# GLA chunk states as 64-column tiles, squares on ScalarE or VectorE, and a replanned order in a hybrid decoder layer

**Profiler page.** One profiled execution on the slowest core, in us unless ns is written; L12 is line 12 of the kernel. 1 busy time (PEld: TensorE's weight loads), 2 busy tenths in 40 slices (PEclk: granted clock), 3 DMA queues, 4 the chain that ended last, 5 costly groups with the idle time before them and its releaser, 6 DMA issues.

```text
span 1299.9 us, 27691 instructions; the slowest of 8 cores (1288.0 to 1299.9 us)
## 1 busy us (share of the span) xinstructions
PE 1224.1 (94%) x9511; PEld 658.3 (51%) x9511; DVE 762.1 (59%) x2242; ACT 733.9 (56%) x1046; POOL 236.2 (18%) x338
## 2 busy tenths in 40 slices
PE   4998899999989999999999999999999999999996
PEld 2444455444544555555555555555555555555542
DVE  4689787655684537753477434674336654345744
ACT  2455655445543457545675556765668657676522
POOL 1244331000221002220123100222001121010200
PEclk9999899999999999999999999999999999999999
DMA  8894877752877629554375433754329444122462
GB/s 248 245 268 148 212 213 212 227 190 89 257 206 214 222 98 244 186 143 151 110 203 186 128 131 116 186 178 115 104 92 272 140 141 139 66 98 78 145 222 103
DMA packets 122945, 218.53 MB, mean 168 GB/s; under 512 B 73776, under 2 KB 82480, under 8 KB 109232
## 3 DMA queue, kind: packets, MB, share of 16 engines
q1 hardware_dynamic: 122800, 216.68, 55.5%
HBM read 167.89 MB, written 32.51 MB: 154 GB/s over the span
## 4 chain that ended last, share of the span: by engine, by line
PE 81%; DMA 6%; DVE 6%; issue 4%; SPq 2%; ACT 1%; POOL 1%; DVEq 0%; POOLq 0%; ACTq 0%
PE ps_pg L529 57%; PE ps_acc L529 14%; PE ps_qk L948 8%; DMA sb_KT<-w_in 4%; PE ps_qk L529 2%; DMA sb_xr<-x 1%; SPq L506 1%; SPq L615 1%; DVE sb_xr L1087 1%; DVE sb_gatedB L905 0%; DMA out<-sb_xr 0%; DMA sb_KT<-w_up_b 0%; DVE sb_oaf L995 0%; DVE sb_ste L886 0%; DMA sb_KT<-w_up_a 0%
## 5 line engine op out<-in xcount | busy, mean ns | idle before, releaser
L956 ACT ACTIVATE sb_PT<-ps_qk 128x1024 bf16<-128x1024 f32 (+2 forms) x445 | 411.6, 969 | 172.3 <-PE ps_qk L948 159.6
L529 PE MATMUL ps_pg<-sb_hT,sb_wbuf 128*128 128x512 bf16 x1536 | 410.6, 379 | 3.5 <-DVE sb_szA L736 1.7
L529 PE MATMUL ps_acc<-sb_V,sb_PT 128*128 128x129 bf16 x3340 | 374.1, 220 | 7.5 <-DVE sb_oaf L995 5.2
L529 PEld LDWEIGHTS ps_acc<-sb_V,sb_PT 128*128 128x128 bf16 x3340 | 263.5, 98 | 128.2 <-issue 23.9
L529 PE MATMUL ps_pg<-sb_wbuf,sb_hT 128*128 128x512 bf16 x864 | 216.9, 381 | 3.8 <-DVE sb_hT L522 1.1
L529 PEld LDWEIGHTS ps_pg<-sb_hT,sb_wbuf 128*128 128x128 bf16 x1536 | 142.6, 98 | 132.5 <-issue 19.0
L1054 DVE SCALAR_TENSOR_TENSOR sb_tmp<-sb_tmp,ps_pg 128x512 f32<-128x512 f32 x112 | 76.8, 686 | 176.5 <-PE ps_acc L529 125.8
L1039 ACT ACTIVATE sb_tmp<-ps_pg 128x512 f32<-128x512 f32 x128 | 76.4, 598 | 124.0 <-PE ps_pg L529 70.0
L1003 POOL TENSOR_TENSOR sb_statE<-sb_statE,sb_mhalf 128x1 f32<-128x1 f32 x128 | 75.2, 591 | 330.4 <-DVE sb_statE L1001 312.8
L948 PE MATMUL ps_qk<-sb_QT,sb_KT 64*128 64x256 bf16 (+1 forms) x1754 | 129.1, 267 | 2.5 <-ACT sb_PT L956 2.4
L529 PEld LDWEIGHTS ps_pg<-sb_wbuf,sb_hT 128*128 128x128 bf16 x864 | 79.7, 98 | 87.0 <-issue 15.3
(11 more groups left out here) (176 smaller groups left out, 1375.5 us busy)
## 6 DMA issues: line engine op xcount, KB each, us to landing
sb_wbuf<-wsc SPq DMA_DIRECT2D x90, 1024.0 KB, 6.0
sb_KT<-w_in SPq DMA_DIRECT2D x112, 256.0 KB, 6.3
sb_xr<-x SPq DMA_DIRECT2D x34, 512.0 KB, 5.6
sb_xa<-x SPq DMA_DIRECT2D x30, 512.0 KB, 4.9
out<-sb_xr SPq DMA_DIRECT2D x30, 512.0 KB, 3.3
wsc<-sb_wbuf SPq DMA_DIRECT2D x13, 1024.0 KB, 6.5
sb_KT<-w_out SPq DMA_DIRECT2D x16, 256.0 KB, 4.2
wsc<-sb_yT SPq DMA_DIRECT2D x2, 1024.0 KB, 9.6
```

What stands on the lines that cost most here:

```text
L529: return P.op(_pe(n), lambda e: e.matmul(out=out_f(), lhsT=lf(), rhs=rf(), start=start, stop=stop, **kw), reads=reads, writes=writes, mode ...
L956: P.op({"act": (0.075 + (hi - lo) / 600.0, 0.1)}, lambda e, c=c, lo=lo, hi=hi: e.activation(out=PT[pt.i][:, :, lo:hi], in_=qk[:, 2 * half: ...
```

**Starting point.**

| | before |
|---|---|
| time, median of 3 runs | 1307.39 us (1305.02 to 1307.62) |
| profiled execution, its time / span of its slowest core | 1303.59 us / 1299.9 us |
| spans of the 8 cores | 1288.0 to 1299.9 us |
| busy: PE, DVE, ACT, POOL | 1224.1 (94%), 762.1 (59%), 733.9 (56%), 236.2 us (18%) |
| chain that ended last | PE 81%, DMA 6%, DVE 6%, issue 4%, SP queue 2% |
| longest single wait of PE | 11.9 us, the first transposes, for the first normalized rows (`hb`) |
| granted PE clock, mean of the core | 0.993 |

**Computes.**

```python
h = rms_norm(x, g_pre)                                   # x: (8, 4096, 1024) f32
proj = h @ w_in                                          # (B, S, 5648)
qa, ka, va, za, qb, kb, vb, zb, lr, gate_a, gate_b = jnp.split(proj, idx, axis=-1)
# mixer A: differential attention, 4 heads, ALiBi slopes; lam from small vectors
oa = rms_norm(diff_attention(qa, ka, va, lam, slopes), g_sub_a) * (1.0 - lam_init)
ya = (oa.reshape(B, S, A_V) * jax.nn.silu(za)) @ w_up_a
# mixer B: gated linear attention (GLA), 4 heads, 64 key and 128 value dims
glog = jax.nn.log_sigmoid(lr @ w_alpha + b_alpha) / GLA_TAU
def step(state, inp):                                    # state: (B, H, 64, 128)
    qc, kc, vc, gc = inp
    b = jnp.cumsum(gc, axis=-2)
    o_inter = jnp.einsum('bhtk,bhkv->bhtv', qc * jnp.exp(b), state)
    a = jnp.einsum('bhtk,bhsk,bhtsk->bhts', qc, kc, jnp.exp(rel))   # rel: causal b_t - b_s
    o_intra = jnp.einsum('bhts,bhsv->bhtv', a, vc)
    state = (jnp.exp(b_last[:, :, 0, :, None]) * state
             + jnp.einsum('bhsk,bhsv->bhkv', kc * jnp.exp(b_last - b), vc))
    return state, o_inter + o_intra
yb = (rms_norm(ob, g_sub_b).reshape(B, S, B_V) * jax.nn.silu(zb)) @ w_up_b
# merge
y = jax.nn.sigmoid(gate_a) * ya + jax.nn.sigmoid(gate_b) * yb
return x + rms_norm(y @ w_out, g_post)
```

**Modification.** The chunk state's two 128x256 matmuls become four of 64 rows by 128 columns, two side by side in the array's column halves (`tile_position`), in a mode of their own that the planner does not let other matmuls into. VectorE then adds them to the state in one operation on 128 partitions, not in two on 64. The sums of squares of both branches' head norms may go to ScalarE as well. The last norm's weights (`gpost`, 512 KB) are loaded at tile 2, not between tiles 0 and 1. The planner's assumed times change: a DMA issue, a transposing DMA's issue, the DMA rate and latency, the delay from a computing engine to the DMA queue, GpSimd's operations, and a handicap for VectorE where there is a choice. `PACE` and `WB` change, so that the order of all instructions is another.

```diff
-PACE = {"att": ((-0.14, 0.98), (0.87, 1.94)), "c": ((0.66, 0.95), (1.49, 1.94)),
-        "g": ((0.04, 0.24), (0.85, 1.05)), "b": ((-1, -0.4), (-0.22, 0.18)), "a": ((-2, -1), (-0.55, -0.45), (0.51, 0.96))}
+PACE = {"att": ((-0.14, 0.98), (0.86, 1.93)), "c": ((0.28, 0.73), (1.53, 2.08)),
+        "g": ((-0.19, 0.01), (0.85, 1.05)), "b": ((-1, -0.4), (-0.23, 0.17)), "a": ((-2, -1), (-0.55, -0.45), (0.51, 0.96))}
...
-        dma_free = 0.0
+        dma_free = 3.4
+        free["sp"] = 1.1
...
-                    if len(o.alts) > 1 and any(max(o.ready, free[a]) + o.alts[a][0] < st + o.alts[e][0] for a in o.alts):
+                    if len(o.alts) > 1 and any(max(o.ready, free[a]) + o.alts[a][0] + (0.42 if a == "dve" else 0.0) < st + o.alts[e][0] + (0.42 if e == "dve" else 0.0) for a in o.alts):
...
-                dma_free = max(dma_free, free[e]) + o.nbytes / 270e3
-                o.fin = dma_free + 1.8
+                dma_free = max(dma_free, free[e]) + o.nbytes / (250e3 if o.nbytes < 300000 else 300e3)
+                o.fin = dma_free + (0.8 if occ > 1.0 else 1.7)
...
-                            t = d.fin + SEM_LAT
+                            t = d.fin + SEM_LAT + (0.95 if "sp" in s.alts and not d.is_dma else 0.0)
...
-                return P.op({"sp": (0.38, 0.0)}, lambda e: e.dma_start(out=fn_out(), in_=src), reads=reads, writes=writes, dma=sem,
+                return P.op({"sp": (0.42, 0.0)}, lambda e: e.dma_start(out=fn_out(), in_=src), reads=reads, writes=writes, dma=sem,
...
-                return P.op({"sp": (0.38, 0.0)}, lambda e: e.dma_start_transpose(out=out_f(), in_=in_f()), reads=reads, writes=writes,
-                            dma=lambda: "tr_" + writes[0], nbytes=2 * nbytes)
+                return P.op({"sp": (1.2, 0.0)}, lambda e: e.dma_start_transpose(out=out_f(), in_=in_f()), reads=reads, writes=writes,
+                            dma=lambda: "tr_" + writes[0], nbytes=nbytes)
...
-                      (wlr_st, w_in[:, C_LR:C_LR + 16].rearrange("(kc p) c -> p kc c", p=128), "wlrst", 1), (gpost[:], gpost_d, "gpost", 2))
-            for n in range(3):
-                P.at((-3, -0.75, 0.8)[n], 1, "c0")
+                      (wlr_st, w_in[:, C_LR:C_LR + 16].rearrange("(kc p) c -> p kc c", p=128), "wlrst", 1))
+            for n in range(2):
+                P.at((-3, -0.75)[n], 1, "c0")
...
-            WB = [-0.2] * 3 + [0.53] * 4 + [2.2] * 8
+            WB = [0.49] * 3 + [1.2] * 4 + [2.2] * 8
...
-                P.op({"dve": _dve(512, 2.0, 1), "act": (0.6, 0.115), "pool": (1.2, 0.05)}, fn, reads=[b, "stgdone"] + skey, writes=[(w, k)])
+                P.op({"dve": _dve(512, 2.0, 1), "act": (0.6, 0.115), "pool": (1.75, 0.05)}, fn, reads=[b, "stgdone"] + skey, writes=[(w, k)])
...
-                    P.op({"pool": (1.3, 0.1)}, lambda e, n=n, src=src: e.tensor_tensor(out=sq[:, n, :], in0=src, in1=src, op=ALU.mult),
+                    P.op({"pool": (1.0, 0.1)}, lambda e, n=n, src=src: e.tensor_tensor(out=sq[:, n, :], in0=src, in1=src, op=ALU.mult),
...
-                        mm(lambda c=c, bS=bS: pg[bS.i][:, c * 256:(c + 1) * 256], khat[:, s, c, :], vb[:, s, c * 256:(c + 1) * 256], True, True, 256,
-                           ["khat0", "khat1", f"vb{s}"], [bS], after=["ste0", "ste1"])
+                        for hh in range(2):
+                            P.op({"pe": (0.004 if hh == 0 else 0.056, 0.17)}, lambda e, c=c, hh=hh, bS=bS, s=s: e.matmul(
+                                out=pg[bS.i][64 * hh:64 * hh + 64, c * 128:(c + 1) * 128], lhsT=khat[:, s, c, 64 * hh:64 * hh + 64],
+                                rhs=vb[:, s, (2 * c + hh) * 128:(2 * c + hh + 1) * 128], start=True, stop=True, tile_position=(0, 64 * hh),
+                                skip_group_check=True),
+                                 reads=["khat0", "khat1", f"vb{s}"], writes=[bS], mode="col64", atom=("S", t, s), after=["ste"] if c == hh == 0 else [])
...
-                    for hh in range(2):
-                        p0 = 64 * hh
-                        P.op({"dve": _dve(256)}, lambda e, hh=hh, p0=p0, bS=bS: e.tensor_tensor(
-                            out=ste[p0:p0 + 64, :, :], in0=pg[bS.i][p0:p0 + 64, :].rearrange("p (c hv v) -> p c hv v", c=2, hv=2)[:, :, hh, :],
-                            in1=state[p0:p0 + 64, :, :], op=ALU.add), reads=[bS, "state"], writes=[f"ste{hh}"])
+                    P.op({"dve": _dve(256)}, lambda e, bS=bS: e.tensor_tensor(
+                        out=ste[:], in0=pg[bS.i][:, 0:256].rearrange("p (c v) -> p c v", c=2), in1=state[:], op=ALU.add), reads=[bS, "state"], writes=["ste"])
                     P.op({"dve": _dve(256)}, lambda e, s=s: e.tensor_tensor(out=state[:], in0=ste[:], in1=eblast[:, :, s:s + 1].to_broadcast([128, 2, 128]),
-                                                                           op=ALU.mult), reads=["ste0", "ste1", "eblast"], writes=["state"])
+                                                                           op=ALU.mult), reads=["ste", "eblast"], writes=["state"])
...
-                        P.op({"dve": _dve(128)}, lambda e, hd=hd, oi=oi, st=st, gb=gb: e.scalar_tensor_tensor(
-                            out=gatedB[gb.i][:, hd * 128:(hd + 1) * 128], in0=cum[:, oi, hd * 128:(hd + 1) * 128], scalar=1.0 / 128, in1=cum[:, oi, hd * 128:(hd + 1) * 128],
-                            op0=ALU.mult, op1=ALU.mult, accum_out=statB[st.i][:, hd:hd + 1]), reads=[f"cum{oi}"], writes=[(st, hd), (gb, hd)])
+                        def square(e, hd=hd, oi=oi, st=st, gb=gb):
+                            to, of = gatedB[gb.i][:, hd * 128:(hd + 1) * 128], cum[:, oi, hd * 128:(hd + 1) * 128]
+                            if e is nc.scalar:
+                                return e.activation(out=to, in_=of, func=AF.Square, scale=1.0 / math.sqrt(128.0), accum_out=statB[st.i][:, hd:hd + 1])
+                            return e.scalar_tensor_tensor(out=to, in0=of, scalar=1.0 / 128, in1=of, op0=ALU.mult, op1=ALU.mult, accum_out=statB[st.i][:, hd:hd + 1])
+
+                        P.op({"dve": _dve(128), "act": (0.29, 0.12)}, square, reads=[f"cum{oi}"], writes=[(st, hd), (gb, hd)])
...
-                    P.op({"dve": _dve(128)}, lambda e: e.scalar_tensor_tensor(
-                        out=otmp[o1.i][:], in0=oaf[o2.i][:], scalar=1.0 / 128, in1=oaf[o2.i][:], op0=ALU.mult, op1=ALU.mult, accum_out=statE[st.i][:, 2:3]),
-                        reads=[o2], writes=[(st, 2), o1])
+                    def square(e):
+                        if e is nc.scalar:
+                            return e.activation(out=otmp[o1.i][:], in_=oaf[o2.i][:], func=AF.Square, scale=1.0 / math.sqrt(128.0), accum_out=statE[st.i][:, 2:3])
+                        return e.scalar_tensor_tensor(out=otmp[o1.i][:], in0=oaf[o2.i][:], scalar=1.0 / 128, in1=oaf[o2.i][:], op0=ALU.mult, op1=ALU.mult,
+                                                      accum_out=statE[st.i][:, 2:3])
+
+                    P.op({"dve": _dve(128), "act": (0.29, 0.12)}, square, reads=[o2], writes=[(st, 2), o1])
                     P.op({"dve": _dve(1)}, lambda e: e.tensor_scalar(out=statE[st.i][:, 3:4], in0=statE[st.i][:, 2:3], scalar1=EPS, scalar2=None, op0=ALU.add),
...
+                    if t == 2:
+                        load(lambda: gpost[:], gpost_d, lambda: "cst2", ["gpost"], 524288, after=[f"szA{s}" for s in range(4)])
```

More of the change, by code:

```diff
@@ L614, in piece @@
                     P.at(v, v + 0.001, ("piece", n, k))
-                P.op({"sp": (0.38, 0.0)}, lambda e: e.dma_start(out=stg[b.i] if rearr is None else stg[b.i].rearrange("p (a c) -> p a c", a=rearr), in_=src),
+                P.op({"sp": (0.42, 0.0)}, lambda e: e.dma_start(out=stg[b.i] if rearr is None else stg[b.i].rearrange("p (a c) -> p a c", a=rearr), in_=src),
                      writes=[b], dma=lambda: f"stg{b.i}", nbytes=262144, claim=[w])
@@ L632, in acquire @@
                 w = P.buf("w")
-                P.op({"sp": (0.38, 0.0)}, lambda e: e.dma_start(out=wbuf[w.i][:, :], in_=wsc[c]), reads=[f"wsc{c}"],
+                P.op({"sp": (0.42, 0.0)}, lambda e: e.dma_start(out=wbuf[w.i][:, :], in_=wsc[c]), reads=[f"wsc{c}"],
                      writes=[(w, k) for k in range(8)], dma=lambda: f"wld{w.i}", nbytes=1 << 20)
@@ L662, in convert @@
                 keep, P.stream = P.stream, (1.5, 2.5) if c in OPENING else (WB[c], WB[c] + 1)
-                P.op({"sp": (0.38, 0.0)}, lambda e: e.dma_start(out=wsc[c], in_=wbuf[w.i][:, :]), reads=[(w, k) for k in range(8)],
+                P.op({"sp": (0.42, 0.0)}, lambda e: e.dma_start(out=wsc[c], in_=wbuf[w.i][:, :]), reads=[(w, k) for k in range(8)],
                      writes=[f"wsc{c}"], dma=lambda: f"wst{w.i}", nbytes=1 << 20)
@@ L717, in stage_a @@
                                                                            op0=ALU.mult, op1=ALU.add), reads=[st], writes=[(st, 1)])
```

(13 more changed lines are left out.)

**Effect.** Faster: a run takes 0.51% less time than it did.

The kernel after takes 1300.36 us (median of 5 runs, 1298.65 to 1302.35) against 1307.39 us: a ratio of 0.9949, 95% interval 0.9933 to 0.9965. On another chip, beside the experiments, it was 0.9951 (0.9934 to 0.9967). Medians are of all executions and ratios of the undisturbed ones alone, since a few, of the kernel before too, took 20 to 200 us longer.

What follows compares the result with a forecast made beforehand. The prediction took PE (TensorE) to bound the kernel, with 39 us idle in the first 260 us. It summed 1307.4 + 3 - 2 - 7 to about 1301.5 us, range 1291 to 1311.

Steps and rivals of the forecast that it cites:

- The mode changes, +3 us: In 32 chunk states, two mode changes of about 0.1 us each add 6.4 us; fewer streamed columns save 3.5: net 3 us more.
- VectorE's relief, -2 us: VectorE loses one of two 419 ns additions per chunk, 13 us, and part of the squares; 2 us of PE's waits given back.
- The new order, -7 us: In the first 260 us, moved gpost load and stores and truer planned times recover 6 to 8 of 39 idle us.
- The squares: Part of the squares leaves VectorE, counted with the lost additions in the 2 us given back to PE.
- The way to the other side: Deferred stores and ScalarE squares precede loads and exponentials; nothing recovered at start, mode changes remain: 1311 us; slower by over 0.2%: 0.22.

**Why the prediction was right, and right for the wrong reason.**

The forecast was 1301.5 us, from a sum of +3 us for TensorE's mode changes, -2 us for VectorE's shorter work and -7 us for the new order; 1300.36 us was measured. That the total came out is luck: of the three terms one has the wrong sign and one is several times too small, and the two errors cancel.

- **Main cause.** The gain comes from VectorE's single addition per GLA chunk in place of two. In the order of the kernel after, with the old 128x256 matmuls, two additions gave 0.9999 of the time before and one gave 0.9902 (1290.10 us; that kernel gets the state of every second head wrong and gives only the price): 12.6 us for 13.4 us of VectorE work. The matmuls in pairs, which make the single addition possible, take back about half of that, and 0.9951 is left. The rest cancels: the new plan alone costs 0.38% (1.0038), and with the squares planned in, the chunk state still the old one, the kernel is back at 0.9999.
- **The mode changes, +3 us: right in direction.** From a 512-column matmul through the state's block to the next went from 434 to 544 ns, 3.5 us over 32 chunks. The runs with and without pairs differ by 6.4 us, with intervals of about 2 us either way on each, so 3.5 us is at the edge of what they allow. The Trainium skill, "TensorEngine Tiling (Array Packing)", Key Properties, says that a change of the tiling mode drains the engine; the trace agrees, with about 0.1 us before the block and 0.13 us after its 0.108 us of columns.
- **VectorE's relief, -2 us: the term that was mis-sized.** It was taken from the 2.7 us that the list of waits of the kernel before gives to the additions (`PE ps_pg L529 <- DVE sb_ste L886: 2.7, 5, 0.9`, us in total, times, longest; the line stands in that list and not in the rows that the forecast named). That wait names only the last release, and shows only part of it. VectorE is busy 59% of the span, but around a chunk its operations stand back to back, and one of 0.42 us pushes back the later reads of PSUM banks that TensorE waits for under other names. Measured, the additions alone are worth 12.6 us: by the starts of matmuls 6.7 us under the addition's name, 3.9 us under the names of other VectorE work, and the rest in waits for ScalarE and transfers. How much work leaves VectorE does not tell what it is worth: the squares alone took 18 us off it and the new plan, with its other order, 42 us (761.7 to 743.8 and to 719.4 us), and neither made the kernel faster.
- **The new order, -7 us: the step that failed.** The new planner times, positions and later gpost load, alone, made the kernel slower (1.0038), and the changed operations with the old plan gave the whole gain (0.9949, 1297.12 us). Of the idle time of the first 260 us, of which 6 to 8 us were to come back, the plan alone recovered 2.8 us (36.1 to 33.3 us, means of the six complete cores). Between 780 and 1040 us it lost 4.9 us (5.0 to 9.9 us idle), in waits for attention's exponentials (0.6 to 2.6 us) and for the keys' transposing DMA (none to 2.4 us). The kernel after has much the same loss there (8.5 us idle). The forecast looked at the stretches with most idle time and took for granted that the rest would stay.
- **The squares** were given a part of the 2 us. Alone they gained nothing (1.0017, 82 of 256 on ScalarE); moved back to VectorE within the new order, they cost 0.4% (0.9990 against 0.9951). By the busy times of the runs a square frees 0.20 us of VectorE and costs ScalarE 0.29 us. Whether they count only in this order, or by their number (148 there), was not separated.
- **The way to the other side**, a new order that recovers nothing while the mode changes stay, at 1311 us, is close to what the new order did: alone it ended 5 us slower. The single addition outweighed it, which that way left out.

Open: what makes up the pairs' 6.4 us beyond the 3.5 us of the blocks themselves. In the two profiled executions the six complete cores differ by 4.3 us on average (1282.0 and 1286.3 us), so part of it may be scatter.

**What to carry to other kernels.**

Where two in-order engines hand PSUM banks to each other, price an operation by what stands behind it in its queue and not only by the waits that carry its name: here 13.4 us of additions, on an engine that was 53 to 59% busy, were worth 12.6 us, while 18 us of squares taken off the same engine in the old order were worth nothing. Read waits by the starts of matmuls as well, since a drawn matmul can hide part of a wait. A matmul shape that saves columns can be worth its mode changes if it saves the next engine an instruction, but first look for a way to have the one instruction without the new mode (no kernel here does that with right results). When a change mixes operations with a new order, time them apart: a plan that fills one stretch may empty another.

**What was not expected of the hardware.**

- An addition of 256 columns from PSUM takes VectorE 421 ns on 128 partitions and 419 to 421 ns on 64: half the partitions save nothing. The Trainium skill, "VectorE: DVE Perf Modes", "Why `tensor_reduce` can't reduce along partition axis", calls each of the 128 partition lanes an independent pipeline along the free dimension; the two durations agree.
- Half the columns in pairs hold TensorE longer: the four 64x128 matmuls take 235 ns from first start to the next matmul, the two of 128x256 took 218 ns, before any change of mode ahead of them is counted.
- A square with its sum is two records, on ScalarE 309 and 188 to 198 ns, on VectorE about 300 and 83 ns, but they overlap: where the engine goes on at once, the next instruction starts 292 ns after the square on ScalarE and 212 ns after it on VectorE.
